# One step of a two-layer hybrid decoder: a deeper ring of raw weights, a two-pass sample tile, one block of value products, and other orders of the odd layer's splits

### What does this kernel compute?

```python
D_MODEL, SEQ, DEC_BATCH, DEC_SEQ, D_RNN = 1024, 1024, 8, 8, 1280
PAST_LEN, PAGE_SIZE, KV_LORA = 4096, 128, 256          # 32 pages for each of 8 requests
def even_layer(x, ...):
    z = rmsnorm(x, ln) @ w_in                           # 1024 -> 2736 columns, split into q, k, v, gates, latents
    ...
    return x + concatenate([o_a, o_b], -1) @ w_out, ... # 1024 -> 1024
def odd_layer(x, ...):
    u, gate = split(rmsnorm(x, ln) @ w_in, 2, -1)       # 1024 -> 2 x 1280
    ...                                                 # convolution, gates, associative scan over time: h
    return x + (h * silu(gate)) @ w_out, ...            # 1280 -> 1024
def page_step(carry, p):                                # paged attention of the sample tokens
    k, v = mla_keys(ckv_pool[layer, phys], kr_pool[layer, phys], pos, w_ukv, kh_norm)
    s = einsum('bqhd,bkhd->bhqk', q, k)
    return update(carry, s, v), None
```

### What was edited?

In the even input projection the raw ring goes from 2 to 5 buffers and the split slots from 10 to 9. In the three projections with token tiles as the stationary operand, the sample tile's high and low parts now stand side by side in 128 stationary columns, and two products (with the weights' high and low parts) replace three; the two halves of the result are added on VectorE, with an instruction of its own. In the paged stage the value products of a request run in one block of eight groups. In the even output projection the second tile runs two chunks behind the first. In the odd layer the input is split in six pieces instead of three, and in its output projection GpSimd splits the second tile before the last four weight chunks, with a new order of TensorE's first two tiles.

```diff
     nc = c.nc
     load_first, load_constants, start_constants, prepare_constants = constants_of
     v, qk, fa = gla_in
-    RAW, PARTS, NX = 2, 10, 3
+    RAW, PARTS, NX = 5, 9, 3
     Q, V, GA, FACQ, CK, GB = range(6)
     blocks = {V: (C_V, VW), Q: (C_Q, 512), FACQ: (C_FA, RANK + QL), GA: (C_GA, VW), CK: (C_CK, KVROW), GB: (C_GB, VW)}
     turn = list(blocks)
...
         w_high, w_low, w_used = c.sem("even_w_high"), c.sem("even_w_low"), c.sem("even_w_used")
         made = c.sem("even_made")
         kept = c.sem("even_kept")
+        paired = c.sem("even_paired")
         stored = [c.sem("even_stored0"), c.sem("even_stored1")]
         fa_turned, fa_kept = c.sem("fa_turned"), c.sem("fa_kept")
         decay_in, floored, soft, summed = (c.sem("decay_" + n) for n in ("in", "floored", "soft", "summed"))
...
 
         def flat(i):
             return pz[units.index(("f", i)) % 2][:, :, :].rearrange("p a n -> p (a n)")[:, 0:TOK]
+
+        def products(t):
+
+            return ((xh, wh), (xh, wl), (xl, wh)) if t < PT else ((xh, wh), (xh, wl))
 
         def pieces(t):
 
...
                 x(2)
                 load_constants(sp)
                 x(3)
-                weights(KC)
-                weights(KC + 1)
+                for m in range(KC, KC + RAW):
+                    weights(m)
                 sp.dma_start(wf2[:, :], d["gla_w_f2"]).then_inc(decay_in, 16)
                 sp.dma_start(resets[:, :], d["resets"].partition_broadcast(P)).then_inc(decay_in, 16)
                 for t in range(4, TILES):
...
 
                 def low_x(t):
                     dve.wait_ge(x_high, t + 1)
+                    if t == PT:
+                        split_low(dve, xh[:, :, TOK:], whole[t % 2][:, :, 0:NS], xh[:, :, cols(t)])
                     split_low(dve, xl[:, :, cols(t)], whole[t % 2][:, :, 0:rows(t)], xh[:, :, cols(t)]).then_inc(x_low, 1)
+
+                def pair(n, b):
+
+                    u = units.index((b, PT))
+                    w = blocks[b][1]
+                    z = pz[u % 2]
+                    dve.wait_ge(made, u + 1)
+                    if b == V:
+                        dst = v[0:NS, PT, :]
+                    else:
+                        i = before[u]
+                        dst = out[0:NS, i % 2, 0:w]
+                        dve.wait_ge(stored[i % 2], 16 * (i // 2))
+                        dve.wait_ge(fa_turned, min(i - 1, TILES))
+                    step(dve, dve.tensor_copy(dst, z[HALVES[1], 0, 0:w]))
+                    dve.tensor_tensor(dst, z[0:NS, 0, 0:w], dst, ALU.add).then_inc(paired, 1)
 
                 def low_w(m):
                     n = chunks[m][3]
...
                     gains(t)
                     low_x(t)
                 prepare_constants(dve)
+                pair_at = {min(PARTS + KC * (turn.index(b) + 1) - 2, len(chunks) - 2): (n, b)
+                           for n, b in enumerate((V, FACQ, GA, CK))}
                 for m in range(KC, len(chunks)):
                     if m == KC * turn.index(GA) + PARTS:
                         floor(0)
                         dve.wait_ge(scaled, 4)
                         floor(1)
                     low_w(m)
+                    if m in pair_at:
+                        pair(*pair_at[m])
 
             @block.tensor
             def _(pe):
...
                             m = KC * turn.index(b) + k
                             if i == 0:
                                 pe.wait_ge(w_low, m + 1)
-                            for part, (x, w) in enumerate(((xh, wh), (xh, wl), (xl, wh))):
-                                mm = pe.matmul(z[0:rows(i), 0, 0:n], x[:, k, cols(i)], w[:, m % PARTS, 0:n],
-                                               start=(k == 0 and part == 0), stop=(k == KC - 1 and part == 2))
+                            for part, (x, w) in enumerate(products(i)):
+                                mm = pe.matmul(z[:, 0, 0:n], x[:, k, i * P:(i + 1) * P], w[:, m % PARTS, 0:n],
+                                               start=(k == 0 and part == 0),
+                                               stop=(k == KC - 1 and part == len(products(i)) - 1))
                             if i == TILES - 1 and k < KC - 1:
                                 mm.then_inc(w_used, 1)
                     mm.then_inc(made, 1)
...
                     split_high(act, wh[:, m % PARTS, 0:n], whole_w(m, n)).then_inc(w_high, 1)
 
                 def keep_v(t):
-                    r = rows(t)
+                    if t == PT:
+                        act.wait_ge(paired, 1)
+                        act.sem_inc(kept, 1)
+                        return
                     act.wait_ge(made, t + 1)
-                    act.activation(v[0:r, t, :], pz[t % 2][0:r, 0, :], ACT.Copy).then_inc(kept, 1)
+                    act.activation(v[:, t, :], pz[t % 2][:, 0, :], ACT.Copy).then_inc(kept, 1)
 
                 def soften(i):
                     if i >= 1:
...
                         if n >= 2:
                             act.wait_ge(stored[n % 2], 16 * (n // 2))
                             act.wait_ge(fa_turned, min(n - 1, TILES))
-                        act.activation(dst, z[0:r, 0, 0:w], ACT.Silu if b == GA else ACT.Copy).then_inc(kept, 1)
+                        if i == PT:
+                            act.wait_ge(paired, (FACQ, GA, CK).index(b) + 2)
+                        if i < PT:
+                            act.activation(dst, z[:, 0, 0:w], ACT.Silu if b == GA else ACT.Copy).then_inc(kept, 1)
+                        elif b == GA:
+                            act.activation(dst, dst, ACT.Silu).then_inc(kept, 1)
+                        else:
+                            act.sem_inc(kept, 1)
                         act.wait_ge(kept, u + 1)
                         name, lo, hi = places[b]
                         act.dma_start(d[name][cols(i), lo:hi], dst[:, w - (hi - lo):]).then_inc(stored[n % 2], 16)
...
     WIDE = HM // 2 * NOPE
     Q4 = NPG // 4
     AT = {"key": 0, "guess": 1, "root": (2, 3, 5), "scale": (6, 7, 8, 9), "biggest": (10, 11, 12, 13), "turn": 15,
-          "maximum": 16, "spread": 18, "shift": (19, 20, 21, 22), "exp": (20, 21, 22, 23), "values": (25, 29),
+          "maximum": 16, "spread": 18, "shift": (19, 20, 21, 22), "exp": (20, 21, 22, 23), "values": (25,),
           "keep": 30, "fold": 33, "add": 34}
     LAST = 35
     RUN = U // len(AT["values"])
...
                                           c.ident[0:HQ, 0:HQ])
                 mm.then_inc(acc_turned, 1)
                 def chunk(t, k):
-                    for part, (x, v) in enumerate(((xh, wh), (xh, wl), (xl, wh))):
+                    products = ((xh, wh), (xh, wl), (xl, wh)) if t < PT else ((xh, wh), (xh, wl))
+                    for part, (x, v) in enumerate(products):
                         for a in range(2):
                             mm = pe.matmul(py[t % 2][:, a, :], x[:, t % 2, k, :], v[:, k, a * 512:(a + 1) * 512],
-                                           start=(k == 0 and part == 0), stop=(k == kc - 1 and part == 2))
+                                           start=(k == 0 and part == 0),
+                                           stop=(k == kc - 1 and part == len(products) - 1))
                     return mm
 
                 pe.wait_ge(x_low, 2)
-                for k in range(kc):
-                    pe.wait_ge(w_low, k + 1)
-                    for t in range(2):
-                        mm = chunk(t, k)
-                        if k == kc - 1:
-                            mm.then_inc(made, 1)
+                for k in range(kc + 2):
+                    for t, kt in ((0, k), (1, k - 2)):
+                        if 0 <= kt < kc:
+                            if t == 0:
+                                pe.wait_ge(w_low, k + 1)
+                            mm = chunk(t, kt)
+                            if kt == kc - 1:
+                                mm.then_inc(made, 1)
                 pe.wait_ge(acc_kept, 1)
                 for h in range(HM):
                     for k in range(2):
...
                     dve.wait_ge(x_high, t + 1)
                     if t >= 2:
                         dve.wait_ge(made, t - 1)
-                    split_low(dve, xl[:, t % 2, :, 0:rows(t)], big[:, :, cols(t)], xh[:, t % 2, :, 0:rows(t)])\
-                        .then_inc(x_low, 1)
+                    low = xl[:, t % 2, :, :] if t < PT else xh[:, t % 2, :, NS:]
+                    split_low(dve, low, big[:, :, cols(t)], xh[:, t % 2, :, 0:rows(t)]).then_inc(x_low, 1)
 
                 step(dve, dve.reciprocal(rden[:, :], ACC[:, 1:, KVL]))
                 dve.tensor_tensor(ACC[:, 1:, 0:KVL], ACC[:, 1:, 0:KVL], over(rden[:, :], 2, KVL), ALU.mult)\
...
                     dve.wait_ge(x_in[t % 2], 16 * (t // 2 + 1))
                     if t >= 2:
                         dve.wait_ge(stored[t % 2], 16 * (t // 2))
+                    if t == PT:
```

(65 more changed lines are left out.)

### Where does the old version spend its time?

How to read it: one execution, slowest core, us unless ns; L and a number is a source line. 1 busy time by engine, 2 the same in 40 slices (tenths; PEclk the granted TensorE clock), 3 DMA queues, 4 the chain that set the end, 5 groups by cost and what they waited for, 6 DMA issues and landing times. The chain is left out here.

```text
span 1868.2 us, 31034 instructions
## 1 busy us (share of the span) xinstructions
PE 1712.4 (92%) x10727; PEld 1461.3 (78%) x10727; DVE 995.8 (53%) x1881; ACT 762.5 (41%) x1618; POOL 388.2 (21%) x596
## 2 busy tenths in 40 slices
PE   6999888779799979999999999995997999999799
PEld 5897688545366649999899899893886898898587
DVE  3311610746566655768668667675425465567511
ACT  5312620425345424545445454552322555454100
POOL 1000000423212223323223223220202113314200
PEclk9999989879899969999999999997998999999899
DMA  5112121420100023312322223211521010113221
GB/s 183 52 49 74 41 82 56 131 82 15 52 23 1 1 74 80 74 37 68 77 56 74 68 58 81 61 43 41 168 85 48 26 51 25 51 43 116 76 68 57
DMA packets 127645, 118.96 MB, mean 64 GB/s; under 512 B 47489, under 2 KB 109778, under 8 KB 127122
## 3 DMA queue, kind: packets, MB, share of 16 engines
q1 hardware_dynamic: 122802, 109.61, 20.2%
q10 hardware_dynamic: 4704, 7.59, 1.1%
HBM read 98.23 MB, written 18.91 MB: 63 GB/s over the span
## 5 line engine op out<-in xcount | busy, mean ns | idle before, releaser
L1619 PE MATMUL pg_k<-keys_queries,latents_high 128*128 128x288 f32 x2048 | 376.1, 306 | 0.0
L1619 PEld LDWEIGHTS pg_k<-keys_queries,latents_high 128*128 128x128 f32 x2048 | 296.1, 189 | 0.5 <-issue 0.4
L2200 PE MATMUL rg_z<-x_odd_high,rg_w_parts 128*128 128x364 f32 (+1 forms) x960 | 242.3, 332 | 8.8 <-DVE x_odd_low L213 8.8
L1686 ACT ACTIVATE sq_p<-pg_k 128x512 f32<-128x512 f32 x256 | 153.2, 599 | 224.7 <-PE pg_k L1619 224.7
L1736 DVE TENSOR_REDUCE ss<-sq_p 128x8 f32<-128x512 f32 x256 | 174.9, 683 | 122.9 <-ACT sq_p L1686 121.9
L1619 PE MATMUL pg_k<-keys_queries,latents_low 128*128 128x288 f32 x1024 | 220.1, 296 | 0.0
L2200 PEld LDWEIGHTS rg_z<-x_odd_high,rg_w_parts 128*128 128x128 f32 x960 | 172.1, 190 | 10.9 <-issue 10.3
L1619 PEld LDWEIGHTS pg_k<-keys_queries,latents_low 128*128 128x128 f32 x1024 | 163.7, 188 | 0.0
L2200 PE MATMUL rg_z<-x_odd_low,rg_w_parts 128*128 128x364 f32 (+1 forms) x480 | 158.6, 330 | 0.0
L1731 DVE TENSOR_TENSOR latents_low<-pg_c,latents_high 128x256 fp32r<-128x256 f32 x256 | 107.5, 420 | 49.5 <-ACT latents_high L1679 45.4
L446 PE MATMUL pz<-w_even_high,x_even_high 128*128 128x512 f32 (+5 forms) x288 | 108.4, 377 | 12.0 <-DVE w_even_low L213 7.7
(11 more groups left out here) (384 smaller groups left out, 3251.5 us busy)
## 6 DMA issues: line engine op xcount, KB each, us to landing
cp<-in_cache_ckv SPq DMA_DIRECT2D x256, 128.0 KB, 2.0
w_even<-in_w_in_even SPq DMA_DIRECT2D x24, 256.0 KB, 2.7
wu<-in_w_in_odd SPq DMA_DIRECT2D x10, 512.0 KB, 4.1
wg<-in_w_in_odd SPq DMA_DIRECT2D x10, 512.0 KB, 5.1
kr<-in_cache_kr SPq DMA_DIRECT2D x256, 16.0 KB, 1.8
out_w<-in_w_out_even SPq DMA_DIRECT2D x8, 512.0 KB, 4.6
out_res<-in_x_p SPq DMA_DIRECT2D x8, 512.0 KB, 4.4
mid_x_mid<-out_y SPq DMA_DIRECT2D x8, 512.0 KB, 2.9
```

Of the source, the lines that this page charges most:

```text
L1619: mm = pe.matmul(pk[p % 2][:, a, 0:WIDE + HQ // 2], w[:, p % CS, k, :], WQ[:, b % 2, k, s, a, :], start=(m == 0 and k == 0), stop=(m == 2 ...
L1686: act.activation(sq[:, p % 2, :, :].rearrange("p (a h) w -> p a (h w)", a=2), pk[p % 2][:, :, 0:WIDE], ACT.Square, scale=QKD ** -0.5).then ...
L2200: mm = pe.matmul(pz[z][:, j, 0:m], w[:, k, :], x[:, k, t0:t0 + m], start=(k == 0 and part == 0), stop=(k == KC - 1 and part == 2))
```

### How fast was the old version?

| | |
|---|---|
| median of three runs | 1871.76 us (1870.1 to 1879.07) |
| the profiled execution: its own time, its span | 1869.95 us, 1868.2 us |
| TensorE busy, weight loads | 1712.4 us (92%), 1461.3 us (78%) |
| VectorE, ScalarE, GpSimd busy | 995.8 us (53%), 762.5 us (41%), 388.2 us (21%) |
| DMA | 118.96 MB, mean 64 GB/s |
| TensorE waits, the longest of all | 16.5 us in 9 waits, before the head transposes (line 967) |

### What happened to the run time?

New time over old: 0.9843, so faster.

The changed kernel takes 1844.49 us (median of four runs, 1841.64 to 1846.9) against 1873.08 us before (four runs): the ratio is 0.9843, with a 95% interval of 0.9812 to 0.9874. The profiled execution took 1846.46 us, its span 1844.5 us.

What follows compares the result with a forecast made beforehand. TensorE, busy 92% of the span, was taken as the bound. Removed matmuls (net about 12.8 us), shorter waits (5 and 4 us), the odd output order (12 us) and the paged stage (1 us) sum to 35 us: 1837 us, range 1823 to 1853.

Steps and rivals of the forecast that it cites:

- The removed products of the input projection are worth 6.8 us: Even input projection: two-pass sample tile removes 32 matmuls, half of them narrower at 0.19 us each, saving 6.8 us.
- The deeper ring takes 5 of 7.7 us of waits: Even input projection: five raw buffers shorten the 7.7 us wait for low weight parts; with one slot fewer, 5 us saved.
- The way to a slower kernel that the prediction named: Sample additions stall five block changes some 4 us each, GpSimd's split delays last weights 17 us: about 1880 us; slower 0.02.
- The first odd matmul waits half as long, 4 us: Odd layer's start: the 8.8 us wait for a third of the tokens halves with half a third, saving 4 us.
- The new order hides 12 us: Odd output projection: 48 of the second tile's 54 matmuls run ahead of the ninth chunk's low part, saving 12 us.
- the odd output projection's removed products less the extra addition: Odd output projection: 20 removed matmuls save 4.7 us, less one more VectorE addition of 1.2 us; 3.5 us forecast.
- the even one: Even output projection: 16 removed matmuls save 3.7 us, less one more VectorE addition of 1.2 us; 2.5 us forecast.
- the paged stage: Paged stage: same products and unchanged 3.3 us wait, but fewer changes between kinds of matmul save 1 us.

### Why was the prediction right, and where its terms were wrong?

The forecast was 1837 us, 35 us less; measured were 1844.49 us, 28.6 us less, within the range. Direction and range held, but several terms were wrong, and that the sum came this near is partly luck. The two terms of the even input projection, 6.8 us for removed matmuls and 5 us for the deeper ring, make 11.8 us together; the stage ended 12.0 to 14.3 us earlier, but nearly all of it came from the ring.

**Main cause.** The largest part of the gain is the ring of raw weights in the even input projection, five buffers instead of two for the loaded chunks, each of which ScalarE splits into a high part and VectorE into a low one before TensorE uses it. Before, in this projection's block of 288 columns, ScalarE had two chunks, waited 5.20 us for the next two to land, and TensorE waited 3.78 us for their low parts; with five buffers five chunks lay ready. With the deep ring and the old three products in the sample tile, this stage ended at 310.7 us instead of 323.0 us, and the kernel took 0.9862 of the time before (0.9846 to 0.9879). With two buffers and ten slots put back in the changed kernel the stage ended at 333.25 us and the ratio was 0.9974 (0.9952 to 0.9996): nearly all was lost. With two buffers and nine slots it ended at 329.89 us, so the buffers do most of it and the slots little. The second part is the new order of the first two tiles in the odd output projection: with the order put back the kernel took 0.9889 instead of 0.9843 of the time before (the intervals overlap), and the stretch from that projection's first matmul to its third tile took 45.4 us again instead of 37.8. The third is the two-pass sample tile at the end: the last seven tiles and the store took 98.8 us (1745.69 to 1844.5) instead of 102.2.

**"The removed products of the input projection are worth 6.8 us": wrong.** The matmuls went and the first four blocks did end earlier: the 288-column block started at 218.51 us with two products and at 222.42 us with three, both with the deep ring. But there TensorE waits for low weight parts behind VectorE's decay chain, and for the sample tile's addition that is queued behind those: 4.74 and 1.68 us of waits with two products (5.7 and 2.2 to 2.4 us in three other traces), 3.88 and 0.47 us with three. The stage ended at 308.7 to 311.1 us with two products and at 310.7 us with three. The step that failed was to count removed matmuls by their distance on TensorE where VectorE ends the wait. Half of the removed matmuls were narrower and put at 0.19 us each, which was too much as well: the changed trace has 0.18 us at 400 columns and 0.13 us at 288, which would make 6.3 us in all.

**"The deeper ring takes 5 of 7.7 us of waits": too small, 12.3 us measured with three products in the sample tile.** The 7.7 us were the waits for low parts alone. A wait of 3.40 us for the accumulation buffer with the sample tile of the block ahead (ScalarE empties it, and had that step queued behind the same chunks) belonged to them, and after these waits the block went on at the lower clock: between 225 and 246 us the granted clock was 0.63 before. The 288-column block took 44.8 us before, 35.7 us with the ring alone; the block ahead of it 58.8 and 55.8 us.

**The two forecasts were not independent.** The two-pass tile with the shallow ring and ten slots ended the stage at 333.2 us, three products with it at 323.0 us. The way to a slower kernel that the prediction named, sample additions queued among VectorE's splits that stall the block changes, is real: it showed as soon as the ring was shallow, where TensorE waited 3.28 us for an addition whose copy came at 91.11 us instead of 79.80 us (87.19 us with two buffers and nine slots, where that wait is gone). In the changed kernel nothing waited for the first addition, and the one at the 288-column block cost no more than the second waits above, 1.7 to 2.4 us.

**"The first odd matmul waits half as long, 4 us": 2.8 us came, and were given back.** The input was split in six pieces instead of three, and the first matmul came 2.8 us sooner after the last transposes. But VectorE's six splits took 13.45 us instead of 10.21, its constants and first convolution follow them, and the first gates, which wait for that convolution, started 36.0 us after the transposes instead of 36.7. TensorE idled 2.96 us before them and ran them mostly at the lower clock (granted 0.50 from 1439 to 1442 us, that is 1.2 GHz), in 6.44 us instead of 4.42. The second channel block started 42.85 us after the transposes instead of 41.52; with three pieces put back it was 41.25, and in five other traces with six pieces 40.8 to 42.1. So of the 4 us nothing clear was left, and in the changed kernel's own trace the six pieces cost 1.3 to 1.6 us. The step that failed was to take an earlier first matmul for an earlier next block, where VectorE's convolution releases the gates.

**"The new order hides 12 us": 7.6 us.** The mechanism was right and its end was mis-sized. It was forecast that the second tile's products fill TensorE's waits for VectorE. But these products need the accumulation buffer that the last block's gate projection holds, and ScalarE empties it only after a square root that waits for VectorE: TensorE idled 6.1 us until 1723.80 us and went on at the lower clock. With the gate activation moved ahead of the root this wait went and the stretch fell to 32.0 us, 13.4 us less than before the change, which shows the cause. It gained nothing in all (ratio 0.9837, 0.9796 to 0.9877), for the later root then delayed VectorE's chain in every channel block (29.25 us for most instead of 28.65).

**Right within a microsecond:** the odd output projection's removed products less the extra addition (3.5 us forecast, 3.4 measured), the even one (2.5 forecast; the lead grew by 1.8 us from the end of the paged stage to the last transposes), and the paged stage (1 us forecast). None of the three was put back alone. In the even output projection the stretch from the end of the first two tiles to the last transposes took 79.6 us instead of 82.0, near the forecast, but the first two tiles, where the second now runs two chunks behind the first, took 32.8 us instead of 32.3: that new order, which the forecast gave no term, gained nothing. In the paged stage the lead grew by 0.4 us over 600 us (first key product at 702.9 and 687.8 us, the first transpose behind the stage at 1302.3 and 1286.8 us), and the wait before the values stayed at 3.3 us; putting the products into one block is worth no more than that.

### What carries over to other kernels?

Count a removed matmul only where TensorE itself ends the stage: where another engine's queue releases the next step, an earlier TensorE waits longer, and here it went on at the lower clock. Before an instruction is added to an engine that works through its queue in order, look at what stands ahead of it there; a copy and addition of 1.4 us were harmless at the first change of blocks behind five raw buffers, and with two buffers and ten slots TensorE waited 3.28 us for them there. When work is pulled forward into an idle stretch, list everything that it needs, the accumulation buffer included, and what frees it.

### What did the runs show of the hardware that was not expected?

In the odd layer VectorE's third convolution step and GpSimd's first cast of the next weights can start within 0.15 us of each other, and a tenth of a microsecond between these starts decides over some 3 us. Two blocks of the changed kernel, VectorE and GpSimd (timeline):

```profile
1553.09 1.28 DVE L2408 SCALAR_TENSOR_TENSOR xc<-up,rg_vecs,xc 128x1024 f32<-128x1024 f32 x1
1553.24 2.03 POOL L2204 CAST rg_w_parts<-wu 128x1024 fp32r<-128x1024 f32 x1 [20.61 <-DMA wx<-in_rg_w_x]
...
1581.82 2.15 DVE L2408 SCALAR_TENSOR_TENSOR xc<-up,rg_vecs,xc 128x1024 f32<-128x1024 f32 x1
1581.85 1.04 POOL L2204 CAST rg_w_parts<-wu 128x1024 fp32r<-128x1024 f32 x1 [20.69 <-DMA wx<-in_rg_w_x]
```

In the first the cast takes 2.03 us instead of 1.04; in the second VectorE's step takes 2.15 us instead of 1.28, the next small step 2.26 us instead of 0.94, and TensorE waited 2.11 us at the gates of that block and ran them partly at the lower clock; from gates to gates this block and the next took together about 3.4 us longer than two others. The Trainium skill, page "SBUF — State Buffer", section "Who interferes with whom", says that a VectorE instruction with two SBUF inputs and a GpSimd instruction that reads SBUF exclude each other, and that the order of issue decides which one is blocked. These rows agree that one of the two is held up by about the length of the other's overlap; the order of issue is not to be read from them, since the cast's recorded start is the later one in both, by 0.15 and by 0.03 us. In the eight traces of this case VectorE's step was the one held up, at 2.09 to 2.16 us, where the cast started ahead of it or at most 0.04 us behind it, and the cast where it started 0.05 us or more behind (wherever both are recorded). The trace before shows no such block, nor does that with the old output order; those with three products, and with two buffers and nine slots, show one each, those with three pieces and with the earlier gate activation two each, that with two buffers and ten slots three. That accounts for some of the spread between executions; whether the change makes these collisions more frequent is open.
